# A hybrid decoder layer on eight cores: the output gate's product before the last half tile of keys, z's behind it, and the early output products among the state's last tiles

### What is the reference?

```python
h = rmsnorm(x, g_pre); u = h @ w_in                      # x: 1024 tokens x 1024
(q_m, k_m, v_m, o_m, z_m, i_m, f_m, q_s, k_s, v_s, z_s, q_c, z_c) = split(u)
q_m, k_m = silu(causal_dwconv(concat(q_m, k_m), conv_w, conv_b))     # 4 heads x 128
h_m = mlstm_chunkwise(q_m, k_m, v_m, i_m + i_bias, f_m + f_bias)     # matrix memory, state over the chunks
y_m = sigmoid(o_m) * head_rmsnorm(h_m, g_mlstm_head) * silu(z_m)
y_s = head_rmsnorm(stick_breaking_attention(q_s, k_s, v_s)) * silu(z_s)    # 4 heads x 64
y_c = head_rmsnorm(memory_cross_attention(q_c, mem)) * silu(z_c)           # 4 heads x 64
return x + rmsnorm(concat(y_m, y_s, y_c) @ w_out, g_post)
```

### Which lines change?

`z_m1` moves from slot 0 to `SLOT_B`, and SyncE issues it and `out3` before it waits for the last half tile of keys. TensorE's order changes in three places: the product of `o_m` comes ahead of `half_tile(3, 1)` and that of `z_m` directly behind it (before, z's passes lay among the state's last tiles); the early output passes of `out0` lie among the state's last tiles and those of `out2` ahead of the `inter_done` matmuls, with only `out1`'s behind them; and in the stick-breaking part the second transposes of head 1 come ahead of value tile 4's later passes. VectorE and ScalarE follow these orders; the z gate is multiplied out on VectorE among the state's tiles, in `gates`, and no longer in the norm's sequence.

```diff
-           "z_s": 2, ... "o_m0": SLOT_B, "z_m0": 2, "z_m1": 0, "out3": 1}
+           "z_s": 2, ... "o_m0": SLOT_B, "z_m0": 2, "z_m1": SLOT_B, "out3": 1}
...
+            panel("z_m1")
+            sp.dma_start(slot_of("out3")[1], w_out[3]).then_inc(s_raw[SLOT_OF["out3"]], 16)
             sp.wait_ge(pj_done, G["k_m31"] + 1)
-            panel("z_m1")
             out_panel(2)
-            sp.wait_ge(o_first, 1)
-            sp.dma_start(slot_of("out3")[1], w_out[3]).then_inc(s_raw[SLOT_OF["out3"]], 16)
...
             values(4, 0, KT)
             sb_turn(1, 0)
             sb_scores(2)
-            values(4, KT, LOW)
             sb_turn(1, 1)
-            values(4, LOW)
+            values(4, KT)
             sb_values(0)
...
             turn_keys(2)
-            half_tile(3, 1)
+            open_group("o_m")
+            columns_of("o_m", "o_m0", 0, OWN)
             add_state(2)
             turn_keys(3)
-
-            open_group("o_m")
-            columns_of("o_m", "o_m1", 1, OWN).then_inc(o_first, 1)
+            columns_of("o_m", "o_m1", 1, OWN).then_inc(pj_done, 1)
+            half_tile(3, 1)
             add_state(3)
-            columns_of("o_m", "o_m0", 0, OWN).then_inc(pj_done, 1)
+            open_group("z_m")
+            columns_of("z_m", "z_m0", 0, OWN)
+            columns_of("z_m", "z_m1", 1, OWN).then_inc(pj_done, 1)
...
             turn_keys(4)
-            open_group("z_m")
-            columns_of("z_m", "z_m0", 0, OWN, 0, KT)
+            output(0, OUT_EARLY, True, 0, 5)
...
             turn_keys(5)
-            columns_of("z_m", "z_m0", 0, OWN, KT, LOW)
+            output(0, OUT_EARLY, True, 5, 9)
             add_state(5)
             turn_keys(6)
-            columns_of("z_m", "z_m0", 0, OWN, LOW)
+            output(0, OUT_EARLY, True, 9)
             add_state(6)
-            columns_of("z_m", "z_m1", 1, OWN, 0, LOW)
-
+
+            output(2, OUT_EARLY, True)
             pe.wait_ge(cst_ready, 1)
             for h in range(H):
                 last = pe.matmul(bank(5 + h // 2, VW, VW * (h % 2)), q_m[:, h, :], cst[:, h, :], start=True, stop=True)
             last.then_inc(inter_done, 1)
-            columns_of("z_m", "z_m1", 1, OWN, LOW).then_inc(pj_done, 1)
...
-            for n in range(3):
-                if n == 2:
...
-                output(n, OUT_EARLY, True)
+            output(1, OUT_EARLY, True)
+
+            pe.wait_ge(y_m, 1)
+            for m in range(H):
+                last = pe.transpose(bank(4, P, P * m), gates[:, P * m:P * m + P], ident[:, :])
+            last.then_inc(yt_done, 1)
...
# VectorE
-            sb_scan(2)
             sb_turned(1, 1)
+            sb_scan(2)
...
             weighted_keys(4)
-            low("z_m1")
+            zg = gates[:, 0:HALF]
+            dve.wait_ge(z_sig, 1)
+            chain(dve.scalar_tensor_tensor(out=zg, in0=bank(BANK["z_m"]), scalar=own_rs, in1=zg, op0=ALU.mult,
+                                           op1=ALU.mult))
             weighted_keys(5)
...
+            chain(dve.tensor_tensor(zg, zg, o_sig[:, :], ALU.mult))
             weighted_keys(6)
             low_out(2)
-            low("out3")
...
-            dve.wait_ge(z_sig, 1)
-            chain(dve.scalar_tensor_tensor(out=sq[:, :], in0=bank(BANK["z_m"]), scalar=own_rs, in1=sq[:, :],
-                                           op0=ALU.mult, op1=ALU.mult))
-            chain(dve.tensor_tensor(sq[:, :], sq[:, :], o_sig[:, :], ALU.mult))
```

More of the change, by code:

```diff
@@ L62 @@
 SLOT_OF = {"k_s": 0, "v_s": 3, "mem_k": 1, "mem_v": 0, "q_s": 2, "q_c": 3, "v_m1": 1, "v_m0": 0, "q_m0": 2, "q_m1": 2,
-           "z_s": 2, "k_m0": 2, "z_c": SLOT_B, "k_m1": 0, "o_m1": 1, "o_m0": SLOT_B, "z_m0": 2, "z_m1": 0, "out3": 1}
+           "z_s": 2, "k_m0": 2, "z_c": SLOT_B, "k_m1": 0, "o_m1": 1, "o_m0": SLOT_B, "z_m0": 2, "z_m1": SLOT_B, "out3": 1}
 PANELS = list(SLOT_OF)
@@ L88 @@
          "v_m5": 2, "v_m6": 3, "z_s": 0, "v_m7": 1}
-BANK |= {"k_m00": 2, "k_m10": 3, "z_c": 0, "k_m20": 1, "k_m30": 2, "k_m01": 3, "k_m11": 0, "k_m21": 1, "k_m31": 2,
-         "o_m": 3, "z_m": 0, "out0": 3, "out1": 1, "out2": 2}
+BANK |= {"k_m00": 2, "k_m10": 3, "z_c": 0, "k_m20": 1, "k_m30": 2, "k_m01": 3, "k_m11": 0, "k_m21": 1, "o_m": 2,
+         "k_m31": 3, "z_m": 0, "out0": 3, "out1": 1, "out2": 2}
 GROUPS = list(BANK)
@@ L301, in hybrid_block @@
         out_hi, out_lo = sem("out_hi"), sem("out_lo")
-        pj_done, o_first = sem("pj_done"), sem("o_first")
+        pj_done = sem("pj_done")
         bank_free = [sem(f"bank_free{b}") for b in range(BANKS)]
@@ L814, in _, with output @@
             half_tile(3, 0)
+            def output(n, passes, first, start=0, end=12):
+                if first and start == 0:
+                    open_group(f"out{n}")
+                    if n:
+                        pe.wait_ge(ns_first, 1)
+                    if n == 2:
+                        wait_low("out3")
+                    else:
+                        pe.wait_ge(out_lo, 3 if n else 2)
+                b = BANK[f"out{n}"]
+                for m in range(start, end):
+                    i, j, k = passes[m]
+                    move = (htp[j][:, k, 0:HALF] if n == 0 else htp[j][:, k, 2 * PW:3 * PW] if n == 1
+                            else wp[j][:, SLOT_OF["out3"], k, :])
+                    y = ytp_early[i][:, k - H, :] if k >= H else ytp_late[i][:, k, :]
+                    last = pe.matmul(bank(b, HALF if n == 0 else PW), y, move,
+                                     start=(first and m == 0), stop=(not first and m == len(passes) - 1))
+                return last
             def turn_keys(t):
@@ L1175, in _ @@
             high("z_m0")
-            conv_first("k", 3, 1)
-            conv_sigmoid("k", 3, 1)
-            high("z_m1")
             act.wait_ge(pj_done, G["o_m"] + 1)
@@ L1182, in _ @@
             act.sem_inc(bank_free[BANK["o_m"]], 1)
-            high_out(2)
+            conv_first("k", 3, 1)
+            high("z_m1")
+            conv_sigmoid("k", 3, 1)
+            high("out3")
+            act.wait_ge(pj_done, G["z_m"] + 1)
+            func(gates[:, 0:HALF], bank(BANK["z_m"]), ACT.Sigmoid, scale=own_rs).then_inc(z_sig, 1)
             def two(t):
@@ L1192, in _ @@
             func(two(ns[:, :, :]), two_banks(1), ACT.Copy).then_inc(ns_first, 1)
-            high("out3")
+            high_out(2)
             act.wait_ge(kv_done, OWN)
             func(two(cst[:, :, :]), two_banks(5), ACT.Copy).then_inc(cst_ready, 1)
-            act.wait_ge(pj_done, G["z_m"] + 1)
-            func(sq[:, :], bank(BANK["z_m"]), ACT.Sigmoid, scale=own_rs).then_inc(z_sig, 1)
             act.preload_act_table_set("natural_log_exp_and_others")
@@ L1472, in _ @@
             conv_scale("q", 1)
+            sb_turned(1, 1)
             sb_scan(2)
-            sb_turned(1, 1)
             sb_share(2)
@@ L1567, in _ @@
                               ).then_inc(yt_low, 1)
+            low("z_m0")
+            weighted_keys(3)
             conv_scale("k", 3, 1)
             conv_gate("k", 2, 1)
-            weighted_keys(3)
+            dve.wait_ge(o_ready, 1)
+            dve.tensor_tensor(o_sig[:, :], o_sig[:, :], g_row[:, 0:HALF], ALU.mult).then_inc(og_ready, 1)
             conv_taps("k", 3, 1)
+            low("z_m1")
             conv_gate("k", 3, 1)
-            low("z_m0")
+            low("out3")
             dve.wait_ge(st_done, 1)
@@ L1579, in _ @@
             weighted_keys(4)
-            low("z_m1")
+            zg = gates[:, 0:HALF]
+            dve.wait_ge(z_sig, 1)
+            chain(dve.scalar_tensor_tensor(out=zg, in0=bank(BANK["z_m"]), scalar=own_rs, in1=zg, op0=ALU.mult,
+                                           op1=ALU.mult))
             weighted_keys(5)
-            dve.wait_ge(o_ready, 1)
-            dve.tensor_tensor(o_sig[:, :], o_sig[:, :], g_row[:, 0:HALF], ALU.mult).then_inc(og_ready, 1)
+            dve.wait_ge(og_ready, 1)
+            chain(dve.tensor_tensor(zg, zg, o_sig[:, :], ALU.mult))
             weighted_keys(6)
             low_out(2)
-            low("out3")
             dve.wait_ge(ns_first, 1)
@@ L1597, in _ @@
             chain(dve.reciprocal(r4[:, :], den[:, :]))
-            y3 = gates[:, 0:HALF].rearrange("p (h e) -> p h e", h=H)
+            y3 = sq[:, :].rearrange("p (h e) -> p h e", h=H)
             chain(dve.tensor_tensor(y3, ns[:, :, 0:DH], ns[:, :, 0:DH], ALU.mult))
@@ L1612, in _ @@
                 ins = dve.scalar_tensor_tensor(out=gates[:, P * h:P * h + P], in0=ns[:, h, 0:DH],
-                                               scalar=cf4[:, h:h + 1], in1=sq[:, P * h:P * h + P], op0=ALU.mult,
+                                               scalar=cf4[:, h:h + 1], in1=gates[:, P * h:P * h + P], op0=ALU.mult,
                                                op1=ALU.mult)
```

### What does the profiler show before the change?

How to read it: one execution, slowest core, us unless ns; L and a number is a source line. 1 busy time by engine, 2 the same in 40 slices (tenths; PEclk the granted TensorE clock), 3 DMA queues, 4 the chain that set the end, 5 groups by cost and what they waited for, 6 DMA issues and landing times.

```text
span 244.4 us, 3568 instructions; the slowest of 8 cores (237.9 to 244.4 us)
## 1 busy us (share of the span) xinstructions
PE 230.4 (94%) x1445; PEld 203.6 (83%) x1445; DVE 170.7 (70%) x266; ACT 120.1 (49%) x167; POOL 2.9 (1%) x19
## 2 busy tenths in 40 slices
PE   7899999999899999999899998799999999999791
PEld 7678889999897998788688896689888889999681
DVE  0657552789896982568799800789998999789723
ACT  2657371486639719731732420645436555571322
POOL 4000000000000000000000000000000000000000
PEclk9999999998869999999999999999999999999997
DMA  5999849999504532003104119952236402924002
GB/s 118 322 328 324 272 146 241 324 318 339 205 13 172 206 86 46 0 0 113 62 0 131 44 21 324 223 206 78 94 121 225 172 0 20 381 118 174 0 0 86
DMA packets 12143, 36.99 MB, mean 151 GB/s; under 512 B 1248, under 2 KB 6368, under 8 KB 9824
## 3 DMA queue, kind: packets, MB, share of 16 engines
q1 hardware_dynamic: 11696, 36.48, 46.0%
q10 hardware_dynamic: 432, 0.29, 0.5%
HBM read 35.20 MB, written 0.52 MB: 146 GB/s over the span
## 4 chain that ended last, share of the span: by engine, by line
PE 59%; DVE 15%; DMA 12%; SPq 7%; ACT 4%; issue 2%; DVEq 0%; ACTq 0%
PE ps L532 42%; DMA nat<-in_x 8%; SPq L413 3%; DMA wraw<-in_w_in 3%; PE ps L896 3%; DVE wlo L1255 3%; PE ps L827 2%; SPq L394 2%; PE ps L766 2%; PE ps L770 1%; PE ps L741 1%; DVE mt L1302 1%; DVE v_s L1291 1%; PE ps L820 1%; ACT k_s L925 1%
## 5 line engine op out<-in xcount | busy, mean ns | idle before, releaser
L532 PE MATMUL ps<-whi,ht 128*128 128x256 f32 (+1 forms) x240 | 45.2, 339 | 0.0
L1255 DVE TENSOR_TENSOR wlo<-wraw,whi 128x2048 fp32r<-128x2048 f32 x15 | 34.3, 2285 | 13.1 <-ACT whi L925 12.7
L532 PEld LDWEIGHTS ps<-whi,ht 128*128 128x128 f32 x240 | 36.4, 190 | 5.2 <-issue 1.3
L925 ACT ACTIVATE whi<-wraw 128x2048 fp32r<-128x2048 f32 (+1 forms) x23 | 31.9, 1385 | 12.3 <-DMA wraw<-in_w_in 8.5
L532 PE MATMUL ps<-ht,whi 128*128 128x512 f32 x128 | 30.7, 392 | 2.5 <-ACT whi L925 2.5
L532 PEld LDWEIGHTS ps<-ht,whi 128*128 128x128 f32 x128 | 23.7, 188 | 7.6 <-issue 2.9
L532 PE MATMUL ps<-wlo,ht 128*128 128x256 f32 (+1 forms) x120 | 23.6, 339 | 0.0
L1412 DVE SCALAR_TENSOR_TENSOR k_m<-k_in,pt,k_m 128x512 f32<-128x512 f32 x24 | 18.0, 751 | 3.4 <-ACT k_m L925 2.8
L532 PEld LDWEIGHTS ps<-wlo,ht 128*128 128x128 f32 x120 | 18.4, 190 | 2.1 <-issue 0.2
L1234 DVE SCALAR_TENSOR_TENSOR ht<-x_raw,pt,ht 128x1024 fp32r<-128x1024 f32 (+1 forms) x10 | 10.7, 1070 | 12.2 <-ACT ht L925 12.0
L592 PE MATMUL ps<-ht,whi 128*128 128x512 f32 x64 | 16.9, 397 | 1.1 <-ACT whi L925 1.1
(11 more groups left out here) (261 smaller groups left out, 392.1 us busy)
## 6 DMA issues: line engine op xcount, KB each, us to landing
wraw<-in_w_in SPq DMA_DIRECT2D x12, 1024.0 KB, 6.4
nat<-in_x SPq DMA_DIRECT2D x4, 1024.0 KB, 9.9
x_raw<-in_x_t SPq DMA_DIRECT2D x6, 512.0 KB, 12.4
x_raw<-in_w_out SPq DMA_DIRECT2D x3, 1024.0 KB, 8.9
wraw<-in_w_mem_kv SPq DMA_DIRECT2D x2, 1024.0 KB, 14.4
braw<-in_w_in SPq DMA_DIRECT2D x2, 1024.0 KB, 6.9
x_raw<-in_x_t SPq DMA_DIRECT2D x4, 256.0 KB, 6.3
vraw<-in_w_in SPq DMA_DIRECT2D x1, 1024.0 KB, 18.1
```

What stands on the lines that cost most here:

```text
L532: last = pe.matmul(dst, stat(i, k), move(j, k), start=(n == 0), stop=(n == 3 * KT - 1))
L925: return act.activation(dst, src, f, **kwargs)
L1255: dve.tensor_tensor(lo, raw, hi.bitcast(F32), ALU.subtract).then_inc(w_lo, 1)
```

### How fast was the old version?

| what | value |
|---|---|
| time, median of 3 runs | 244.12 us (243.91 to 245.96) |
| time of the profiled execution | 246.47 us |
| its span, slowest core | 244.4 us (cores 237.9 to 244.4 us) |
| TensorE busy with matmuls | 230.4 us, 94% |
| VectorE, ScalarE busy | 170.7 us (70%), 120.1 us (49%) |

### Faster or slower?

Run time went up by 3.0%.

| what | before | after |
|---|---|---|
| time, median | 244.01 us (243.36 to 245.96, 4 runs) | 253.66 us (250.32 to 254.78, 4 runs) |
| ratio to the kernel before | | 1.0295, 95% interval 1.0237 to 1.0354: slower |
| time of the profiled execution, its span | 246.47, 244.4 us | 250.32, 248.4 us |
| spans of the cores | 237.9 to 244.4 us | 244.8 to 248.4 us |

The ratios in this text leave out executions over 1.5% above the fastest of the same kernel: of the changed kernel those of 254.62 and 254.78 us (250.32 and 252.70 us are left), and two of the ten of the last experiment.

The account below looks back on a forecast made before the run. TensorE, 94% busy, was taken to bound the kernel, so time moves with its idle. 244.1 + 3.7 idle - 0.9 stick-breaking + 0.5 waits + 1.5 clock = 248.9 us; predicted 248.7, range 246.2 to 251.2.

Parts of the forecast that it names:

- Idle goes from 1.8 to about 5.4 us, +3.7: TensorE's idle behind the `inter_done` matmuls, waiting for norm, gates and copies with only `out1`'s 1.5 us as cover: +3.7 us.
- The sequence loses 0.8 us: The norm's sequence of 6.3 us loses the z gate, about 0.8 us, and takes 5.5 us, of which 4.0 are idle.
- The stick-breaking reorder takes back the 0.9 us wait: In the stick-breaking part, the new order removes a TensorE wait of 0.9 us: -0.9 us.
- Waits for z_m1's low part and for the state's weighted products: +0.5: New TensorE waits for z_m1's low part and the state's weighted products, estimated at +0.5 us.
- Half of some 3 us, +1.5: An idle of 4 us just ahead of the late passes may lower TensorE's clock: +1.5 us, likely but not certain.
- almost four microseconds: Time TensorE ran at 0.50, the 1.2 GHz level, after the thin stretch at 65 to 67 us in the profile before.

Follow-up runs that it names:

- the last experiment: The kernel before without 16 of the 24 passes of the output gate's left half (o_m0), 1.92 us of TensorE's work: 245.12 us, ratio 1.0033.

### Why the prediction missed: right in its direction and its idle, too small in the clock and in the new waits

The prediction was 248.7 us with a range of 246.2 to 251.2; the median was 253.66 us, outside it, and the ratio of 1.0295 stands for 251.2 us, at its upper edge. It forecast +4.7 us (its own terms add up to +4.8), and +7.2 us is what the ratio gives.

**Main cause.** In the kernel before, TensorE's three pieces of independent work of 5.8 us each (48 units of 0.12 us) lay where it would have had to wait: the output gate's product over the convolution of the last half tile of keys, z's over the state's last tiles, the early output products over the norm of the heads and its copies. The change moves the gate's product ahead of the half tile, where the part of it measured here covers nothing. With a third of the product left out (16 of the 24 passes of one half, 1.92 us) in its new place, TensorE reached the last tile's scores 1.9 us sooner and no later stretch moved; with as much of its other half left out in the old place the kernel gained nothing (1.0033, interval 0.9994 to 1.0072), as the scores then waited 1.3 us for the convolution. Once the gate's product is gone from there, z has to cover the convolution, the output passes have to cover the state's tiles, and the norm is left with 1.5 us of cover. TensorE's waits show what that came to on the slowest core: 1.3 us more for weighted keys, 0.7 for z's weights, 2.6 for the gates, 1.3 for the copies behind them, 5.9 us in all, or about one such piece of cover; the lower clock comes on top. With all early output passes put back behind the state's tiles the kernel still took 1.0207 times the time before: the tail was whole, but the tiles waited. So the hole can be pushed about, and putting the output passes back does not close it. That the half of the gate's product next to `add_state(2)` covers only what the half tile had covered there before, the wait for weighted keys 2, was read from the trace and not tried; nor was a kernel with the gate's product alone put back, so its share of the loss is measured for a third of it only.

**"Idle goes from 1.8 to about 5.4 us, +3.7": right.** TensorE waits 4.2 us for the gates and 1.4 us for the copies, 5.6 in all against 1.6 and 0.1 (the last early pass of `out2` began at 233.07 us, the first late one at 233.33), which is +3.9.

**"The sequence loses 0.8 us": right.** From the first step of the norm to the end of the gates it took 6.3 us before and 5.5 us after. The stretch from the `inter_done` matmuls to the transposes fell by 1.0 us.

**"The stick-breaking reorder takes back the 0.9 us wait": right.** That stretch is 1.0 us shorter on every core, and the kernel before with this order alone ran at 0.9970 (0.9945 to 0.9994).

**"Waits for z_m1's low part and for the state's weighted products: +0.5": the step that failed most.** They came to about 2.3 us. The profile names 0.8 to 1.3 us for weighted keys 2, which the 5.5 us half tile had covered and 2.9 us of gate product do not, and 0.7 us for z_m1's low part, which is made behind the convolution's taps on VectorE. The 2.3 is what is left when the stretches are added: the one from the third turn of keys to the last tile's scores grew by 7.9 us, the next one, to the `inter_done` matmuls, shrank by 0.5, and the one to the transposes by 1.0, so the transposes start 6.4 us later; 1.5 of that is out2's work, now ahead of them, and 2.6 the longer wait for the gates.

**"Half of some 3 us, +1.5", the clock: right in kind, too small.** On the slowest core the clock fell to 0.50 at 230.0 us, ahead of the transposes, and stayed there for 10.2 us; on six of the eight cores it was low for 6.8 us. Transposes and late passes took 0.45 + 2.2 = 2.6 us longer in the median core. With thrown-away matmuls in the idle they took 0.66 and 5.9 us again, and the kernel ran at 1.0229. The prediction took its size from "almost four microseconds" of low clock at 67 us. The trace of the kernel before has 3.4 us of it, on core 0 alone: core 4, whose TensorE was busy for only 0.34 of the microsecond from 65 us on, stayed at 1.00. So that row was thin ground for the step, and that it came out right in kind was in part luck. In the tail of the slowest core the low stretch took in 2.1 us of the wait for the gates, the transposes, 1.4 us of copies and 5.6 us of late passes. The Trainium skill, "TensorE: Matmul & The Clock Gate", Part 1, says that the gate has two levels only, 1.2 and 2.4 GHz; the windows of the tail agree, 0.50 or 1.00 with other values only where a window holds the change. Earlier in the trace of the kernel before a third value of the granted clock stands, 0.81 from 58 to 67 us on core 0. The same page of the Trainium skill, "HAM oscillation — how this bites in real kernels", tells of a wait between two groups of matmuls after which the second starts at the low clock; the trace agrees, with 4.2 us of wait and 1.13 us for transposes of 0.65.

The sum as measured is 3.9 + 2.3 + 2.6 - 1.0 = 7.8 us (8.0 by the stretches, 7.2 by the ratio), against 3.7 + 0.5 + 1.5 - 0.9 = 4.8 forecast. The new waits make up 1.8 us of the difference and the clock 1.1.

### What carries over to other kernels?

When independent matmuls are moved, list the waits that they cover and the waits at the new place, in us each: a kernel bound by TensorE's order has a fixed supply of cover, and a pass that goes where there is no wait is paid in full wherever the hole opens next. Leaving a part of the work out in either place and comparing the stretches shows which of them covers a wait. A hole directly ahead of the last dense passes can cost more than its length: with 4.2 or 2.8 us of it the clock fell, and the late passes took 8.1 and 8.0 us in the median core where they had taken 5.9.

### What did the runs show of the hardware?

- In the changed kernel the clock fell 2.1 us after the last early matmul had ended on the slowest core, and 2.0 to 4.7 us after it on the eight cores, on three of them while the transposes ran, which began 4.2 us after it. With the wait for the gates cut to 2.8 us, by out2's early passes behind the `inter_done` matmuls, it still fell on all eight cores, 1.9 to 4.5 us after TensorE had stopped.
- In four kernels with a wait of 1.4 to 1.6 us there (the kernel before, the same with the stick-breaking order alone, the same with a part of the gate's product left out, and the changed kernel with all early output passes put back) it stayed up on every core. In these out2's early passes also filled the 1.4 us between transposes and late passes, so the share of that second wait in the fall is open.
- Once low it stayed so through dense work: on core 2 the late passes began at 234.66 us and the clock rose at 240.3.
- With 4.0 us of thrown-away matmuls in the hole it held on seven cores, though TensorE still stood still for 0.4 and 1.4 us with only 0.66 us of transposes between them; on the eighth core it fell 0.9 us into the late passes.
